# Rounded value rows begin four rows later and stay alternate to row 106, in a product-key retrieval layer

### What does this kernel compute?

```python
experts = (e1 * PEER_KEYS + e2).reshape(n_tok, PEER_HEADS * PEER_TOPK)
gate = jax.nn.softmax(sc, axis=-1).reshape(n_tok, PEER_HEADS * PEER_TOPK).astype(h.dtype)
...
def chunk_fn(args):
    xc, ec, gc = args
    act = jax.nn.gelu(jnp.einsum('tkd,td->tk', u_tab[ec], xc), approximate=False)
    return jnp.einsum('tk,tkd->td', gc * act, v_tab[ec])
```

### What was edited?

The first rounded row is 72 and not 68, and the rows from 92 to 107 are rounded every second one and not all. Before, the rounded rows are 68, 70, ... 90 and 92 to 124: 45. After, they are 72, 74, ... 106 and 108 to 124: 35. The ten rows 68, 70, 93, 95, ... 107 become plain. The deal of the gathered pairs over the rows stays.

```diff
-DENSE_FROM = 92
-FAST = list(range(CW + AHEAD, DENSE_FROM, 2)) + list(range(DENSE_FROM, KEYS - LAST))
+DENSE_FROM = 108
+FAST = list(range(CW + AHEAD + 4, DENSE_FROM, 2)) + list(range(DENSE_FROM, KEYS - LAST))
```

### What did one profiled run look like?

One profiled execution on the slowest core, in us unless ns is written; L12 is line 12 of the kernel. 1 busy time (PEld: TensorE's weight loads), 2 busy tenths in 40 slices (PEclk: granted clock), 3 DMA queues, 4 the chain that ended last, 5 costly groups with the idle time before them and its releaser, 6 DMA issues.

```text
span 1664.8 us, 20769 instructions
## 1 busy us (share of the span) xinstructions
PE 1574.0 (95%) x7640; PEld 1181.4 (71%) x7640; DVE 1252.0 (75%) x2612; ACT 395.6 (24%) x770; POOL 671.5 (40%) x536
## 2 busy tenths in 40 slices
PE   8999999999999997999999888999999999959997
PEld 7788887987555584788788776666667666436784
DVE  4443358215778977999996898978978797698998
ACT  2301024202111202111112566222222222002442
POOL 2000000001574663536548222446556565576460
PEclk9999999999999998999999999999999999979999
DMA  7613310583999996889989767999999999999994
GB/s 301 209 57 106 116 58 1 206 330 131 334 389 400 354 399 259 312 334 394 387 329 409 282 200 218 339 388 399 410 410 409 409 410 410 410 395 409 401 391 167
DMA packets 153680, 510.66 MB, mean 307 GB/s; under 512 B 14519, under 2 KB 41144, under 8 KB 144964
## 3 DMA queue, kind: packets, MB, share of 16 engines
q0 software_dynamic: 74672, 271.55, 42.5%
q1 hardware_dynamic: 78908, 237.79, 38.0%
HBM read 497.71 MB, written 16.29 MB: 309 GB/s over the span
## 4 chain that ended last, share of the span: by engine, by line
PE 73%; DMA 11%; DVE 11%; issue 2%; ACT 1%; POOL 1%; DVEq 0%; ACTq 0%
PE ps L794 72%; DMA arena<-in_u_cols_dram 6%; DMA arena<-in_v_tab_dram,experts 3%; DVE arena L1754 2%; PE ps L806 1%; DVE arena L1736 1%; DVE arena L1743 1%; DVE arena L1780 1%; DMA arena<-in_w_in_dram 1%; DVE arena L1821 1%; DMA arena<-in_w_o_dram 1%; DVE arena L1420 0%; POOL arena L753 0%; ACT arena L1130 0%; DVE arena L1423 0%
## 5 line engine op out<-in xcount | busy, mean ns | idle before, releaser
L794 PE MATMUL ps<-arena 128*128 128x256 f32 (+7 forms) x4520 | 1097.2, 402 | 39.1 <-DVE arena L1743 10.4
L794 PEld LDWEIGHTS ps<-arena 128*128 128x128 f32 (+2 forms) x4520 | 738.0, 183 | 343.5 <-issue 157.6
L753 POOL DMA_INDIRECT arena<-in_u_tab_dram,experts x256 | 346.6, 1354 | 619.4 <-DVE dots L1754 363.5
L765 POOL DMA_INDIRECT arena<-in_v_tab_dram,experts x256 | 314.5, 1229 | 120.7 <-issue 61.2
L1780 DVE SCALAR_TENSOR_TENSOR arena<-arena,coef 128x1024 f32<-128x1024 f32 x242 | 312.0, 1289 | 25.4 <-DMA arena<-in_v_tab_dram,experts 24.9
L1754 DVE CUSTOM_DVE_ANT_0 arena<-arena 128x1024 f32<-128x1024 f32 x256 | 311.4, 1219 | 19.6 <-DMA arena<-in_u_tab_dram,experts 19.0
L1130 ACT ACTIVATE arena<-ps 128x256 f32<-128x256 f32 (+2 forms) x212 | 89.3, 427 | 594.7 <-PE ps L794 517.0
L794 PE MATMUL ps<-h_low,u_high 128*128 128x256 f32 x464 | 153.2, 330 | 4.3 <-DVE u_low L1846 3.6
L794 PE MATMUL ps<-h_high,u_low 128*128 128x256 f32 x464 | 131.2, 283 | 0.0
L794 PE MATMUL ps<-h_high,u_high 128*128 128x256 f32 x464 | 131.1, 283 | 0.0
L1846 DVE TENSOR_TENSOR u_low<-arena,u_high 128x1024 fp32r<-128x1024 f32 x58 | 70.8, 1220 | 56.4 <-ACT u_high L1300 56.3
(11 more groups left out here) (160 smaller groups left out, 1426.1 us busy)
## 6 DMA issues: line engine op xcount, KB each, us to landing
arena<-in_u_cols_dram SPq DMA_DIRECT2D x128, 512.0 KB, 6.9
arena<-in_v_tab_dram SPq DMA_DIRECT2D x128, 512.0 KB, 7.0
arena<-in_w_in_dram SPq DMA_DIRECT2D x37, 1024.0 KB, 5.4
arena<-in_w_pq_dram SPq DMA_DIRECT2D x8, 1024.0 KB, 7.4
arena<-in_w_o_dram SPq DMA_DIRECT2D x8, 1024.0 KB, 9.5
gates_kept<-arena SPq DMA_DIRECT2D x16, 512.0 KB, 3.5
arena<-gates_kept SPq DMA_DIRECT2D x8, 1024.0 KB
beta_copies<-beta_rows SPq DMA_DIRECT2D x1, 4608.0 KB
```

The lines of the kernel that those rows point to most:

```text
L753: nc.gpsimd.indirect_dma_start(out=u_ring[:, n % ROWS, :], out_offset=None, in_=u_tab[0], in_offset=bass.IndirectOffsetOnAxis(ap=experts[: ...
L765: nc.gpsimd.indirect_dma_start(out=v_ring[:, n % ROWS, :], out_offset=None, in_=v_tab[0], in_offset=bass.IndirectOffsetOnAxis(ap=experts[: ...
L794: return nc.tensor.matmul(dst, lhsT, rhs, start=start, stop=stop, skip_group_check=True)
```

### How fast was the old version?

| what | before |
|---|---|
| time, median of 3 runs | 1666.5 us (1662.69 to 1666.78) |
| profiled execution, its time | 1666.66 us |
| its span | 1664.8 us |
| busy over the span | PE 95%, DVE 75%, ACT 24%, POOL 40% |
| L1754 DVE, dot of a gathered row | mean 1219 ns |
| L1780 DVE, weighing of a gathered row | mean 1289 ns |
| L1829 and L1831 DVE, low parts of a rounded row | mean 1218 and 416 ns |
| 1450 to 1500 us | PE busy 29.74 us, granted clock 0.80, DMA share 1.01, 397 GB/s |
| 1580 to 1600 us | PE busy 20.00, DVE 19.93 us, granted clock 1.00, DMA share 1.01, 389 GB/s |

### What happened to the run time?

The edit hardly moved the run time (+0.39%).

The changed kernel takes 1672.78 us (median of 7 runs, 1669.59 to 1673.94) against 1666.77 us (7 runs, 1662.69 to 1669.77): the ratio is 1.0039, 95% interval 1.0023 to 1.0054, so it is some 6 us slower (4 to 9). The experiments further down were each compared with 26 runs of the kernel before, of median 1665.12 us, so their ratios say more than their times in us. The profiled execution has a span of 1669.4 us against 1664.8 and took 1671.16 us.

A forecast was written before the change was run, and what follows sets the result against it. The prediction took the value rows to be bound by TensorE from 1484.75 us on. Its terms, -1.6 for an earlier row 72, +5.8 for eight plain rows and +1.9 for the slow clock, gave +6 us: 1672.5 us, range 1666 to 1678.

The forecast's parts named there:

- 8 x 0.73 = 5.8: From row 72 on, 8 more rows are plain, each costing TensorE 0.73 us: 5.8 us lost.
- DVE (16.3 us less of parts) and ACT would gain nothing: In the value rows DVE and ACT lose ten sets of parts, DVE 16.3 us, but DVE is off the path.
- rows 68 to 71 would fill the gap, and a new gap open at row 72: TensorE's idle 19.28 us before row 68 takes rows 68 to 71, some 14 us; TensorE waits at row 72 instead.
- the start: Ahead of the first rounded row: row 72 starts at 1489 against 1490.64, 1.6 us won; slow clock behind it costs 1.9.
- the bytes that the DMA moves by row 72 as nearly the same: Four early rows release four loads earlier that push into the gathers, but bytes due by row 72 are nearly the same.
- 1.6 us won by an earlier row 72: Row 72 starts at 1489 us against 1490.64 before.
- 1.9 us for the slow clock behind the wait: The pair at row 72 runs slow after the wait: 9.03 us less 0.98 of wait and 6.17, 1.9 us lost.
- the sum: Whole kernel: -1.6 + 5.8 + 1.9 = +6 us, giving 1672.5 us.
- The way to a faster kernel: Clock stays up, row 72 ready by 1480: 10.6 less 5.8 us won, some 1662 us; faster by over 0.3%: chance 0.08.

### Why was the prediction right, and where it missed?

- The outcome: 1672.5 us, slower by some 6 us, was forecast; 1672.78 us and 1.0039 (1.0023 to 1.0054) were measured. The main cause is TensorE's own time for rows 93, 95, ... 107, which became plain in a stretch where TensorE never waits. With only these eight made plain the kernel was slower by 0.32% (0.17 to 0.47), and its stretch from row 74 to the last three rows took 5.8 us more, as in the changed kernel; 8 x 0.73 = 5.8 was the estimate from the rows before (a plain and a rounded row together 6.17 us, a rounded one behind another 2.72).
- The Trainium skill, "FP8 and Floating Point Precision", section "TensorE Precision Notes", has true FP32 take four passes through the array. The rows agree roughly: one of the four float32 matmuls of a plain row took 0.86 us (3.45 / 4), one of the twelve of a rounded row 0.23 us (2.72 / 12), a ratio of 3.8.
- That DVE (16.3 us less of parts) and ACT would gain nothing was right. DVE was full in the dense rows, 19.93 of 20 us, but kept ahead of TensorE, which was busy for 20.00 of 20 us there: eight sets of parts less gave nothing back. The margin was thin, and the prediction didn't look at it: before, the parts of row 98 were ready 0.4 us before TensorE began it.
- That rows 68 to 71 would fill the gap, and a new gap open at row 72, was right: TensorE's wait was 19.28 us ahead of row 68 and is 20.05 us ahead of row 72.
- The step that missed is the start. The prediction took the bytes that the DMA moves by row 72 as nearly the same, hence 1.6 us won by an earlier row 72, less 1.9 us for the slow clock behind the wait, so 0.3 us lost. The bytes weren't the same: between the end of row 62 and DVE's low parts of row 72 the direct loads moved 7.45 MB and not 5.89, and DVE's idle time rose from 14.3 to 18.4 us, more than the 2.7 us of work that it was spared. So the parts began 53.3 us after the end of row 62 where they began 51.8 before. Row 72 itself started 0.5 us sooner (55.0 and 55.5), as TensorE before was still at rows 70 and 71 when the parts lay ready. The pair of rows 72 and 73 took 1495.50 - 1486.97 = 8.53 us against 6.17, so 2.4 us went to the slow clock: by row 74 1.9 us were lost in the changed kernel, and 1.6 with the late start alone.
- That the sum met the median to 0.3 us is in part luck. Counted from the end of row 62, the last three rows start 7.7 us later, 1.9 for the start and 5.8 for the eight rows, and the times of all runs say 6 (4 to 9).
- Why the start wasn't won: the DMA is full there (409 GB/s, share 1.03, in the gap), and plain rows run early free their buffers early, so that their loads take the place of gathered rows, for which DVE waits ahead of the low parts. The 1.56 MB more of direct loads are 3.8 us at 409 GB/s, by estimate, and DVE's idle time grew by 4.1. With value rows 66 to 77 of the changed kernel fetched by half, 3.1 MB less, its first rounded row came 9.5 us sooner and it was 7.8 us faster by the ratios (some 3 us either way). With the first rounded row moved to 80 in the kernel before, that row started 80.8 us after the end of row 62, and 80.1 before. That holding the early loads back would win the start is not shown; no such kernel was run.
- By the Trainium skill, "DMA: Bandwidth & Descriptors", section "Queues, rings and completion order", each DMA engine takes turns between its queues packet by packet. The trace is in keeping with it, though no run here shows in what portions the queues share: with ten direct loads issued in that stretch and not eight, a gathered row of the u table took a median of 18.3 us from issue to landing and not 11.7.
- The way to a faster kernel, gathers not held back and row 72 ready by 1480 us, didn't come about; in its trace row 72 started at 1486.97 us.
- What stays open: whether the late start costs 2 us or nothing. Its ratio alone is 1.0011 (0.9995 to 1.0027). Counted from the end of row 62, the last three rows start 2.1 us later with the start at 72 alone and 2.5 with the start at 80; these are single traces, in which two kernels with the same program up to row 92 differed by 0.3 us at row 74.

### What carries over to other kernels?

A cheaper form of a step is worth its price only in the stretch where its engine never waits: eight rows given up there cost 5.8 us in the traces and some 5 by the times, and six given up ahead of a wait on a full DMA cost hardly more than two did (2.5 us against 2.1 in single traces, both within the noise of their times). A long wait of the busiest engine isn't always room that a new order of its work can win: look at what the last wait before it hangs on. Here it was a queue at its full rate; less work for the waiting engine didn't shorten the wait, and fewer bytes did. Where profiled executions differ upstream by as much as the effect, count times from an event that both programs reach by the same work.

### What did the runs show of the hardware?

- The clock fell in the gap wherever the gap stood: it was granted at 0.50, with TensorE idle, from 1465 to 1475 us ahead of row 68 before, from 1475 to 1485 ahead of row 72 in the changed kernel, and from 1505 to 1515 with the first rounded row moved to 80, so the lower of the two levels (1.2 of 2.4 GHz), and the twelve matmuls of row 72 then took 5.26 us (1486.97 to 1492.23), where a rounded row behind a plain one took 3.14 at 1.00 (1490.64 to 1493.78 before). The Trainium skill, "TensorE: Matmul & The Clock Gate", Part 1, gives 1.2 GHz for an idle array and 2.4 GHz for a busy one; the trace's 0.50 and 1.00 agree.
- I hadn't expected the DMA to be so sharp a limit: the 3.1 MB left out are 7.7 us at 409 GB/s, and DVE's idle time from the end of row 62 to the low parts of row 72 fell from 18.4 to 10.3 us.
